# Both layers of a two-layer trunk: the first layer's mask moved into its scan, the second layer's query projected turned, and three tiled groups a pair in place of four

### What does this kernel compute?

```python
def _sb_block(q, q_pos, k, v, k_pos):
    z = jnp.einsum('bqhd,bkhd->bhqk', q, k, ...) * (SB_HEAD_DIM ** -0.5)
    mask = k_pos[None, :] < q_pos[:, None]
    log_beta = jax.nn.log_sigmoid(z)
    log_stay = jnp.where(mask, jax.nn.log_sigmoid(-z), 0.0)
    later = lax.cumsum(log_stay, axis=3, reverse=True) - log_stay
    a = jnp.where(mask, jnp.exp(log_beta + later), 0.0)
    return jnp.einsum('bhqk,bkhd->bqhd', a, v...)

def _diff_block(q, q_pos, k, v, k_pos, lam):
    s = jnp.einsum('bqhcd,bkhcd->bhcqk', q, k, ...) * (DA_HEAD_DIM ** -0.5)
    mask = (k_pos[None, :] // CHUNK) <= (q_pos[:, None] // CHUNK)
    p = jax.nn.softmax(jnp.where(mask, s, MASK_VALUE), axis=-1)
    w = p[:, :, 0] - lam * p[:, :, 1]
    return jnp.einsum('bhqk,bkhe->bqhe', w, v...)

# layer one: q, k, v, g = split(h @ w_in_a); y = (o * silu(g)) @ w_out_a
# layer two: k, v = split(h @ w_kv_b); q, g = split(h @ w_in_b)
#            q and k: rotary on the first 16 of every 64 features
```

### What does the change do?

- Layer one: the scores are no longer masked. The scan starts from 0, and its second operand is a table with a single 1 in each query's row, at the key just before the query: the running product is multiplied by the stay factor and the table's value is added. The mask matmuls of prompt and samples are gone. The smallest two of a pair's eight score units ride in the second group, in free columns of its banks.
- Layer two: the prompt's query is projected with the weights as stationary operand, so that it comes out turned. The rotary rows of it (16 of 64 partitions) go to HBM and into a packed buffer, are rotated there on VectorE in six operations for each half of the heads, and go back the same way. The first half's way lies beside the last projection chunk, the second half's beside the first pairs. 32 of the query's 40 transposes are gone. The smallest score unit of a pair rides with the second, and ScalarE reads the gate's second half before the last output.

```diff
-    return np.concatenate([
-        np.where(k < q, 0.0, NEG), np.where(k // HD <= q // HD, 0.0, NEG),
-        np.where(np.arange(NEW)[None, :] < q % NEW, 0.0, NEG), np.eye(P)], axis=1).astype(np.float32)
+    last = np.arange(SEQ)[None, :] == SEQ - P + q - 1
+    last_new = np.arange(KEYS)[None, :] == PAST + q % NEW - 1
+    return np.concatenate([last, last_new, np.where(k // HD <= q // HD, 0.0, NEG), np.eye(P)], axis=1).astype(np.float32)
...
         def chunk_dst(kind, c, t):
 
-            if kind == "aq" and t < NT:
-                return qT[:, NT * c + t, 0:SEQ]
+            if kind in ("aq", "bq") and t < NT:
+                return (qT if kind == "aq" else qbT)[:, NT * c + t, 0:SEQ]
...
+        GROUPS_A = ((0, 1), (2, 3, 6, 7), (4, 5))
+        SCORED = (1, 2, 5, 6, 7, 8, 5, 6)
+
+        def unit_cols(u):
+
+            w = P * (UNITS[u][1] + 1)
+            return slice(SEQ - w, SEQ) if u >= 6 else slice(0, w)
...
+            def qb_rows(h, n, c):
+
+                return qbT[HD * c + HALF * n:HD * c + HALF * (n + 1), 4 * h:4 * (h + 1), 0:SEQ]
+
+            def gather(h):
+                wait_chunk_read(sp, YB - 2 + h)
+                for n in range(2):
+                    for c in range(2):
+                        sp.dma_start(q_out[h, n, c], qb_rows(h, n, c)).then_inc(s_qmove, 16)
+                sp.wait_ge(s_qmove, MOVES * h + 64)
+                for n, part in enumerate((rot1, rot2)):
+                    sp.dma_start(part[HD * h:HD * (h + 1), :], q_out[h, n].rearrange("c r p n -> (c r p) n")).then_inc(s_qmove, 16)
+
+            def put_back(h):
+                sp.wait_ge(s_qr, 2 * (h + 1))
+                for n, part in enumerate((rot1, rot2)):
+                    sp.dma_start(q_out[h, n].rearrange("c r p n -> (c r p) n"), part[HD * h:HD * (h + 1), :]).then_inc(s_qmove, 16)
+                sp.wait_ge(s_qmove, MOVES * h + 128)
+                for n in range(2):
+                    for c in range(2):
+                        sp.dma_start(qb_rows(h, n, c), q_out[h, n, c]).then_inc(s_qmove, 16)
+
+            gather(0)
...
+                if p == 0:
+                    put_back(0)
+                elif p == 1:
+                    sp.wait_ge(b_s, HEAD + 1)
+                    gather(1)
+                elif p == 3:
+                    put_back(1)
...
+                read_g(1, p, 1)
                 if more:
                     read_o(p, NT - 1)
-                read_g(1, p, 1)
...
+            def turn_pairs(h, step):
+
+                a = slice(HD * h, HD * (h + 1))
+                if step == 0:
+                    dve.wait_ge(s_const, 48)
+                    dve.wait_ge(s_qmove, MOVES * h + 96)
+                    nc.vector.tensor_tensor(rsin1[a], rot1[a], tsin[a], ALU.mult)
+                elif step == 1:
+                    link(nc.vector.tensor_tensor(rsin2[a], rot2[a], tsin[a], ALU.mult))
+                elif step == 2:
+                    nc.vector.tensor_tensor(rot1[a], rot1[a], tcos[a], ALU.mult)
+                elif step == 3:
+                    link(nc.vector.tensor_tensor(rot2[a], rot2[a], tcos[a], ALU.mult))
+                elif step == 4:
+                    nc.vector.tensor_tensor(rot1[a], rot1[a], rsin2[a], ALU.subtract).then_inc(s_qr, 1)
+                else:
+                    nc.vector.tensor_tensor(rot2[a], rot2[a], rsin1[a], ALU.add).then_inc(s_qr, 1)
...
-                st = stay[:, u % 4, w - 1:0:-1]
-                nc.vector.tensor_tensor_scan(ex[:, u % 2, 0:w - 1][:, ::-1], st, st, 1.0, ALU.mult, ALU.bypass)\
+                here = slice(SEQ - w, SEQ - 1)
+                nc.vector.tensor_tensor_scan(ex[:, u % 2, here][:, ::-1], stay[:, u % 4, w - 1:0:-1], opens_p[:, here][:, ::-1],
+                                             0.0, ALU.mult, ALU.add)\
                     .then_inc(a_ex, 1)
 
             def mul(p, u):
                 w = P * (UNITS[u][1] + 1)
                 dve.wait_ge(a_ex, p * 8 + (HEAD + u + 1))
-                b = beta[:, u % 4, 0:w - 1]
-                nc.vector.tensor_tensor(b, b, ex[:, u % 2, 0:w - 1], ALU.mult).then_inc(a_mul, 1)
+                b = beta[:, u % 4, 0:w]
+                nc.vector.tensor_tensor(b, b, ex[:, u % 2, SEQ - w:SEQ], ALU.mult).then_inc(a_mul, 1)
...
+            def pair_b(p, b, more, p_turn=None):
                 for u in range(NT):
                     combine(p, u)
-                    if first and u == 0:
-                        maxes(0, 1)
-                        read_group("q2b", 3, qbT)
+                    if p_turn is not None and u + 4 * p_turn >= 2:
+                        turn_pairs(1, u + 4 * p_turn - 2)
                     if u == 2 and more:
                         g_low(1, p + 1, 1 - b)
-                    if u < 2:
-                        maxes(p, u + 2)
-                    elif more:
-                        maxes(p + 1, u - 2)
-
-            maxes(0, 0)
-            read_group("q2b", 1, qbT)
+                    if u == 0:
+                        maxes(p, 2)
+                    if u == 2 and more:
+                        maxes(p + 1, 0)
+                    if u == 3 and more:
+                        maxes(p + 1, 1)
+                        maxes(p + 1, 3)
...
-            def scores_a(p, two):
-
-                for u in (2 * two, 2 * two + 1):
+            def scores_a(p, group):
+
+                for u in GROUPS_A[group]:
                     h, q = UNITS[u]
                     rows, w = slice(HD * h, HD * (h + 1)), P * (q + 1)
-                    pe.wait_ge(a_sig, p * 8 + (HEAD + u - 3))
-                    mm(ps[u % 4][:, 0:w], qT[rows, p, P * q:P * (q + 1)], kT[rows, p, 0:w], start=True, stop=True)
-                for u in (2 * two, 2 * two + 1):
-                    q = UNITS[u][1]
-                    mm(ps[u % 4][:, P * q:P * (q + 1)], identb, mask_sb, start=False, stop=True, skip_group_check=True)\
+                    if u < 6:
+                        pe.wait_ge(a_sig, p * 8 + (HEAD + u - 3))
+                    mm(ps[u % 4][:, unit_cols(u)], qT[rows, p, P * q:P * (q + 1)], kT[rows, p, 0:w], start=True, stop=True)\
                         .then_inc(a_z, 1)
...
-                    if u % 2 == 0 and u < 4:
-                        scores_a(p, 2 + u // 2)
-                    elif u % 2 == 0 and more:
+                    if u == 0:
+                        scores_a(p, 2)
+                    elif u in (4, 6) and more:
                         scores_a(p + 1, u // 2 - 2)
...
-                if add_mask:
-                    for g in range(2):
-                        mm(ps[2 + g][:, PAST:KEYS], identb, mask_new, start=False, stop=True, skip_group_check=True)\
-                            .then_inc(ready, 1)
+                    last.then_inc(ready, 1)
...
+                pe.wait_ge(b_p, p * (2 * NT) + (HEAD + 2 * u - 2))
+                if p % 4 == 0 and u == 0:
+                    pe.wait_ge(s_qmove, MOVES * (p // 4 + 1))
+                score_tiles(p, u)
+                if u == 1:
+                    score_tiles(p, 3)
+
+            def score_tiles(p, u):
...
-                        wait_group_read(pe, "q2b", HALVES[1][0])
                         gate(1, p, b, 2 * u)
-                    if u < 2:
-                        scores_b(p, u + 2)
-                    elif more:
+                    if u == 0:
+                        scores_b(p, 2)
+                    elif u > 1 and more:
                         scores_b(p + 1, u - 2)
-                    if (p, u) == (0, 0):
-                        wait_group_read(pe, "q2b", HALVES[1][1])
-                    else:
+                    if (p, u) != (0, 0):
                         gate(1, p, b, 2 * u)
-                    if (p, u) == (0, 1):
-                        wait_group_read(pe, "q2b", HALVES[1][2])
-                        wait_group_read(pe, "q2b", HALVES[1][3])
                     turn_b(p, u)
                     if u:
                         values_b(p, u - 1)
                     gate(1, p, b, 2 * u + 1)
                 if not more:
                     pe.wait_ge(b_wt, p * NT + (HEAD + NT - 1))
-                    pe.wait_ge(s_rot, 7)
-                    turn("q2b", NT)
+                    pe.wait_ge(s_rot, 3)
+                    turn("q2b", 0)
...
-            for idx in range(NT):
-                pe.wait_ge(s_rot, 6)
-                turn("q2b", idx)
```

More of the change, by code:

```diff
@@ L60 @@
 C_N = C_SE2 + 2 * ROWS
+C_TURN = C_N
+C_ALL = C_TURN + 2 * SEQ
 def constant_table():
-    t = np.zeros((P, C_N), np.float32)
+    t = np.zeros((P, C_ALL), np.float32)
     p = np.arange(P)
@@ L80, in constant_table @@
         t[:, C_SIN + HALF * i:C_SIN + HALF * (i + 1)] = np.sin(ang)
+    ang = np.arange(SEQ, dtype=np.float32)[None, :] * inv[p // 4 % HALF, None].astype(np.float32)
+    t[:, C_TURN:C_TURN + SEQ] = np.cos(ang)
+    t[:, C_TURN + SEQ:C_ALL] = np.sin(ang)
     comp = (p // NEW) % 2
@@ L146, in build @@
         ident = const[:, C_ID:C_ID + P]
[L147 to L150, removed]
```

(107 more changed lines are left out.)

34 lines of the change are left out of this document (13 added, 21 removed).

### What does the profiler show before the change?

The page is one execution under the profiler, slowest core; times in us unless marked ns, Lnnn a source line. Parts: engine busy times, 40 slices in busy tenths (PEclk is TensorE's granted clock), DMA queues, the critical chain, the costliest instruction groups (busy, mean ns, idle before and its releaser), DMA issues.

```text
span 890.7 us, 14899 instructions
## 1 busy us (share of the span) xinstructions
PE 855.6 (96%) x5758; PEld 662.4 (74%) x5758; DVE 483.8 (54%) x911; ACT 404.4 (45%) x891; POOL 31.1 (3%) x79
## 2 busy tenths in 40 slices
PE   5999999999999999999999999999989999899997
PEld 4677676777677777766888888888867787777785
DVE  4442333323288888587458444342376666477835
ACT  5251211112277676576357412332246666567622
POOL 0000000000000000021000000000000000022000
PEclk9999999999999999999999999999999999999999
DMA  9957464775331201398424124252221121297522
GB/s 305 365 216 259 146 248 153 285 296 180 111 142 48 72 25 48 132 348 322 149 91 142 54 89 188 71 189 71 71 72 48 38 86 45 103 323 281 200 90 118
DMA packets 72915, 138.57 MB, mean 156 GB/s; under 512 B 4368, under 2 KB 31376, under 8 KB 72720
## 3 DMA queue, kind: packets, MB, share of 16 engines
q1 hardware_dynamic: 69360, 126.60, 41.1%
q0 software_dynamic: 3200, 11.01, 3.3%
q10 hardware_dynamic: 288, 0.04, 0.0%
HBM read 121.38 MB, written 16.25 MB: 155 GB/s over the span
## 4 chain that ended last, share of the span: by engine, by line
PE 86%; DVE 5%; ACT 3%; issue 2%; DMA 2%; SPq 1%; ACTq 0%; DVEq 0%
PE bank L1824 21%; PE bank L1826 20%; PE bank L1825 20%; PE bank L1900 3%; PE bank L1874 2%; PE bank L2021 2%; PE bank L2040 2%; PE bank L2032 2%; PE bank L2186 2%; PE bank L2170 2%; PE bank L2100 2%; PE bank L2079 2%; DMA arena<-in_mod_w_a 1%; PE bank L2240 1%; PE bank L2179 1%
## 5 line engine op out<-in xcount | busy, mean ns | idle before, releaser
L1824 PE MATMUL bank<-w_parts,h_parts 128*128 128x512 f32 x516 | 205.5, 398 | 0.2 <-DVE w_parts L1282 0.2
L1826 PE MATMUL bank<-w_parts,h_parts 128*128 128x512 f32 x516 | 201.2, 390 | 0.0
L1825 PE MATMUL bank<-w_parts,h_parts 128*128 128x512 f32 x516 | 201.1, 390 | 0.0
L810 ACT ACTIVATE w_parts<-arena 128x1024 fp32r<-128x1024 f32 (+1 forms) x58 | 60.8, 1048 | 168.1 <-PE bank L1826 160.7
L1285 DVE TENSOR_TENSOR w_parts<-arena,w_parts 128x1024 fp32r<-128x1024 f32 (+1 forms) x58 | 70.4, 1214 | 103.1 <-ACT w_parts L810 102.8
L1824 PE MATMUL bank<-h_parts,w_parts 128*128 128x320 f32 (+1 forms) x320 | 117.4, 367 | 5.7 <-ACT arena L967 3.4
L1824 PEld LDWEIGHTS bank<-w_parts,h_parts 128*128 128x128 f32 x516 | 96.9, 188 | 24.9 <-issue 4.9
L1826 PEld LDWEIGHTS bank<-w_parts,h_parts 128*128 128x128 f32 x516 | 96.8, 188 | 20.9
L1825 PEld LDWEIGHTS bank<-w_parts,h_parts 128*128 128x128 f32 x516 | 97.0, 188 | 18.8
L1825 PE MATMUL bank<-h_parts,w_parts 128*128 128x320 f32 (+1 forms) x320 | 104.6, 327 | 0.0
L1826 PE MATMUL bank<-h_parts,w_parts 128*128 128x320 f32 (+1 forms) x320 | 104.6, 327 | 0.0
(11 more groups left out here) (187 smaller groups left out, 1267.6 us busy)
## 6 DMA issues: line engine op xcount, KB each, us to landing
arena<-in_w_in_a SPq DMA_DIRECT2D x32, 512.0 KB, 4.1
arena<-in_mod_w_b SPq DMA_DIRECT2D x12, 1024.0 KB, 6.7
arena<-in_mod_w_a SPq DMA_DIRECT2D x10, 1024.0 KB, 10.8
arena<-in_mod_w_kv SPq DMA_DIRECT2D x8, 1024.0 KB, 6.8
arena<-in_cache_a_k SPq DMA_DIRECT2D x16, 512.0 KB, 6.2
arena<-in_cache_a_v SPq DMA_DIRECT2D x16, 512.0 KB, 5.0
arena<-in_w_kv_b SPq DMA_DIRECT2D x16, 512.0 KB, 3.8
arena<-in_w_in_b SPq DMA_DIRECT2D x16, 512.0 KB, 3.9
```

The source lines that it names most:

```text
L810: nc.scalar.activation(weight_slot(n)[:, 0, a:D], wraw[n % 2][:, a:D], ACT.Copy).then_inc(s_whi, 1)
L1824: mm(out, ah, wh, start=start, stop=False)
L1825: mm(out, ah, wl, start=False, stop=False)
L1826: return mm(out, al, wh, start=False, stop=stop)
```

### How fast was the old version?

| what | value |
| --- | --- |
| median of 3 runs | 890.28 us |
| profiled execution, its own time | 892.52 us |
| its span in the trace | 890.7 us |
| PE busy | 855.6 us (96%) |
| DVE busy | 483.8 us (54%) |
| ACT busy | 404.4 us (45%) |
| chain that ended last | PE 86%, DVE 5%, ACT 3%, issue 2%, DMA 2% |
| first layer's pairs | about 242 to 367 us |
| first layer's samples | about 372 to 421 us |
| second layer's pairs | about 650 to 764 us |

### Did it help?

Change in run time: -1.6%.

The changed kernel takes 876.35 us, the median of four runs (875.48 to 877.35), against 889.91 us before (median of four, 889.54 to 891.89). The ratio is 0.9844 with a 95% interval of 0.9825 to 0.9862: faster by some 14 us. The profiled executions lie further apart, 873.7 against 890.7 us of span: the one before, at 892.52 us, was slower than all four timed runs, and the one after was the fastest of its four. 1.3 us of that distance is in the opening, where the change doesn't act: behind a wait of 2.13 us, TensorE's granted clock was 0.50 from 36 to 38 us in the execution before, and 1.00 in the one after.

What follows compares the result with a forecast made beforehand. TensorE was taken to bound the kernel where the change acts, so what it is spared shortens the span. The terms 6 + 3.5 + 1 + 4.5 + 1 = 16 us gave 874.5 us, range 869.5 to 881.

Steps and rivals of the forecast that it cites:

- First layer's pairs: Layer one's pairs: mask matmuls gone and smallest score group riding in another, 0.76 us a pair, about 6 us for eight.
- The masks: Layer one's pairs: a mask group takes 0.12 us, four a pair, so removing them saves 0.48 us a pair.
- the grouping: Smallest score group riding in another: saves about 0.28 us a pair in layer one, about 0.24 in layer two.
- Layer one's samples: Mask matmuls between scores and sigmoids go, but DMA is 92% busy at 324 GB/s: counted 1 us.
- Fewer transposes and a shorter start of layer two's pairs: Layer two: 32 query transposes gone, 3.5 us; their waits and idle time around the first pair gone, 1 us.
- The way through HBM: Layer two's query: first half has a projection chunk (about 27 us), second half three pairs; cost counted as nothing.
- a term that the prediction put at nothing: The query's way through HBM was counted as nothing; the forecast sum has no term for the kernel's end.
- Layer two's pairs: Pairs behind the first: 0.37 us of waiting for the gate's reading and about 0.24 of grouping; 0.6 a pair, 4.5 us.
- The strongest way to a slower kernel: Scan with multiplication and addition takes half as long again, VectorE limits layer one's pairs: 898 us; chance of slower 0.05.

### Why was the prediction right, and where its terms were off?

The prediction was 874.5 us, within 869.5 to 881; the kernel takes 876.35 us, against 889.91 before. The main cause is the one forecast: TensorE has no slack in the pairs of either layer or in the projections, and what it is spared there shortens the kernel. Its busy time fell by 14.4 us (855.6 to 841.2) and the timed median by 13.6. It is busy 117.8 of 120 us in the first layer's pairs after the change, as it was 123.7 of 125 before.

- First layer's pairs, said to give 6 us (0.48 for masks and 0.28 for grouping a pair): the trace shows 4.7, from 127.2 to 122.4 us between the first scores and the last pair's values. The masks were sized right: without them, four groups on both sides, a pair went from 15.56 to 15.10 us. The term that was mis-sized is the grouping: scored in four groups the changed kernel's pair takes 15.10 us, in three 14.91, so it gives 0.19. The prediction took the row's duration of 0.49 us for the group, but the next instruction starts 0.42 us after it. Eight pairs at 0.46 + 0.19 us would give 5.2; one pair in seven has a period of 15.19 us, a loss of 0.3 that is not there with four groups, and the first pair gains less than the others.
- Layer one's samples, said to give 1 us: five profiled executions without the mask matmuls take 46.7 to 48.7 us where the one before took 49.3. Since the DMA was 92% busy there, no more than 1 us was expected; 1.6 to 2.6 us came in the four that kept the clock, with a DMA share of 0.95 in the changed kernel. Which part of it is masks and which is the loads' own scatter was not separated.
- Fewer transposes and a shorter start of layer two's pairs, said to give 4.5 us: beside the projection 1.9 us (231.8 to 229.9 or 230.0, in all three kernels with the turned query), and 2.9 at the start (11.6 to 8.8). With everything but the turned query that start takes 12.4 us, so the turned query is worth 3.6 there; the other edits alone make this start 0.8 us longer. The way through HBM holds up no score, as was said: the first half's last load is issued by 635.7 us, the scores start at 640.2 us right behind the projection, and what VectorE waits for the rows (5.8 us in all) is not on the path. By time the turned query is worth 5.3 us (882.83 us without it, ratios 0.9904 and 0.9844), by the stages that it changes 4.1 us, the loss at the end included.
- Not foreseen: with the turned query the end of the kernel takes 69.4 to 69.8 us, without it 68.4. This gives back 1.1 us, a term that the prediction put at nothing; it is told below.
- Layer two's pairs, said to give 4.5 us as 0.6 a pair (seven pairs at that price make 4.3): the trace shows 4.6 us. That the total fits is luck, since a steady pair gains 0.76 us and not 0.6, and two pairs lose. With ScalarE's read of the gate put back behind the last output, the pair takes 14.00 us in place of 13.60, and TensorE waits 0.37 us for it; the rest of the way from 14.36 is the grouping, 0.36 us and not 0.24. A tiled group costs more than its own 0.37 us: the last of the gate's matmuls before it and the first behind it stand 0.24 and 0.26 us from the next one in place of 0.15. With the 0.21 us by which the other group grows (0.81 to 1.02 us from its start to the gate) this is 0.37 + 0.09 + 0.11 - 0.21 = 0.36 us. Against this, two of the seven pairs lose 0.24 and 0.42 us, where VectorE has a rotation between its steps; without the turned query only the second of them is there, the rotation of the samples.
- The strongest way to a slower kernel, a scan that takes half as long again with multiplication and addition, did not happen: 816 ns of mean after, 818 before. Nor does VectorE bound the pairs at 101.2 of 120 us.

The stages give 4.7 + 2.6 + 1.9 + 2.9 + 4.6 - 1.1 = 15.6 us between the two profiled executions, and the opening's 1.3 us makes the 17.0 of their spans. Those 1.3 us are the clock's and not the change's: the granted clock was 0.50 from 36 to 38 us before and 1.00 after, behind the same wait (2.13 and 2.12 us). The timed difference is 13.6 us, 2.4 less than the 16 that were forecast. The profiled execution after flatters the change. It is the fastest of its four, and of the five kernels without masks it alone kept its clock in the first pair (18.0 us up to the first values, 18.6 to 19.0 in the other four) and had the shortest samples (46.7 us, 47.3 to 48.7 in the others). With the middle of the other four, 18.7 and 47.5 us, the stages would give 14.1 us; this is an estimate from single executions. How often the clock falls in timed runs can't be seen.

### What carries over to other kernels?

Where one engine is full, price a removed instruction by the distance between the starts of its neighbours, with and without it, and not by its own row: rows overlap, and a tiled group lengthens the step before it too. In such a stretch, look through the other engines' orders for a read that the full engine waits for once a round: moving one line gave as much as regrouping the matmuls (0.40 and 0.36 us a pair in layer two). A round trip of rows through HBM that lies beside a long projection can be cheaper than turning them on a full TensorE; here it was worth 4 to 5 us.

### What did the runs show of the hardware?

**A tiled group lengthens the step before it.** The last full-array matmul of 320 columns ahead of a group of 64x64 or 64x128 tiles stands 0.24 us from the group's start; the same matmul stands 0.15 us from the next of its kind or from a group of full-array transposes. The Trainium skill, "TensorEngine Tiling (Array Packing)", Key Properties, says that changing the tiling mode drains TensorE; the trace agrees ahead of the group, with these 0.09 us. Behind the group the first full-array matmul stands 0.25 to 0.26 us from the next, but behind transposes it stands at 0.23, so at most 0.03 us of that is the tiling's.

**Short waits, and sometimes half the clock behind them.** In four of the five executions without masks the granted clock fell from 1.00 to 0.50 in the first pair, behind three waits (1.28 us of idle time together, 1.51 in the kernel with four groups), and the gate's matmuls went from 0.15 to 0.27 us apart. In the fifth, that of the changed kernel, the same 1.28 us left it at 1.00. In the opening a wait of 2.1 us was followed by 0.50 in two of six executions. So idle time of this size does not settle by itself whether the clock falls. The one execution before had less idle time in the first pair (waits of 0.29 and 0.22 us ahead of the transposes) and no dip; that the missing masks bring the dip is likely and not shown by one execution. The level is the lower of its two, 1.2 GHz in place of 2.4. The Trainium skill, "TensorE: Matmul & The Clock Gate", What's actually happening, gives these two levels; the 0.57, 0.81 and 0.83 of the windows are read as mixtures of them, since the distances of the gate's matmuls in these stretches are 0.15 or 0.27 us.

**A later landing at the end, its cause open.** GpSimd stores the last samples' outputs to HBM, and SyncE, when they have landed, loads them back. Timelines of POOL and of SyncE's queue before:

```profile
824.65 2.00 POOL L770 DMA_DIRECT2D o_scratch<-gate_a  x4 [9.02 <-ACT gate_a L1163]
...
828.04 0.34 SPq L705 DMA_DIRECT2D arena<-o_scratch  x1
```

and after:

```profile
806.56 1.99 POOL L834 DMA_DIRECT2D o_scratch<-gate_a  x4 [9.02 <-ACT gate_a L1225]
...
811.18 0.35 SPq L769 DMA_DIRECT2D arena<-o_scratch  x1
```

3.39 us became 4.62. It is 3.39 in all three kernels without the turned query and 4.58 to 4.96 in all three with it, though those stores, their sizes and their issue are the same and the query's round trip had its last load issued some 130 us earlier. The slowest of the last two stores lands 1.8 us after its issue in the three without and 3.0 to 3.4 us in the three with it. The trace shows a candidate: in all three kernels with the turned query, two packets of the instruction queues, 16 KB and 8 KB, start 2.3 us after the first of these stores is issued, while the last stores are under way. DMA view of the changed kernel from 808.5 to 811 us (queue, packets, MB, share):

```profile
q8 instruction: 1, 0.02, 2.9%
q14 instruction: 1, 0.01, 1.3%
```

In the kernels without it no such packet starts between 0.8 and 7 us after that first issue. That these packets hold the stores up was not tried, nor was the extra tensor in HBM or the longer history of the queues.
